# Hybrid conv and state-space block on 8 cores: the mix stage's weights in units of 2 MB instead of 4 MB, row sum joined half by half, one store of the output

### What does this kernel compute?

```python
h = rmsnorm(x, norm_mix_pre)
proj = h @ w_in                                  # 2048 x (2048 + 1024 + 2048 + 16)
c_a, c_g, z, xbc, dt_raw = split(proj)
u = silu(layernorm(conv31(c_a * sigmoid(c_g))))  # causal, depthwise
xs, b, c = split(silu(conv4(xbc)))               # causal, depthwise
y = ssd_chunked(xs, softplus(dt_raw + bias), a_head, b, c) + xs * d
y = group_rmsnorm(y * silu(z)) * ssd_norm_w
x = x + rmsnorm(concat([u, y]) @ w_out, norm_mix_post)
h = rmsnorm(x, norm_ffn_pre)
x = x + rmsnorm((silu(h @ w_gate) * (h @ w_up)) @ w_down, norm_ffn_post)
```

### What does the change do?

The units of glu, c and z become 2 MB: one slot, one transfer of 128 rows of 16 KB, half as many columns of the contraction in each. There are 8, 2 and 4 of them instead of 4, 1 and 2. MIX_ORDER has one block followed by two glu units, four times, instead of two blocks followed by two glu units of twice the size. With no wide unit in the mix stage no slot is passed over, and each 2 MB is given back when it has been multiplied. From w_out on the stream has the form that it had. The extra products that were tied to half of a wide unit are tied to the unit of the same number.

At the end TensorE waits for each half's sum ahead of that half's product, not for both ahead of the first. The output is made by one instruction of 512 columns and stored by one transfer from SyncE's queue.

```diff
-GLU_K = WIDE // (2 * DC)
+GLU_K = STEP // (2 * DC)
...
-MIX_ORDER = ([u for i in range(GLU_UNITS // 2) for u in (("block", 2 * i), ("block", 2 * i + 1), ("glu", 2 * i), ("glu", 2 * i + 1))]
+MIX_ORDER = ([u for i in range(GLU_UNITS // 2) for u in (("block", i), ("glu", 2 * i), ("glu", 2 * i + 1))]
...
-        stream = [({"glu": w_glu, "c": w_c, "block": w_blocks, "z": w_z}[kind][n], STEP if kind == "block" else WIDE)
-                  for kind, n in MIX_ORDER]
+        stream = [({"glu": w_glu, "c": w_c, "block": w_blocks, "z": w_z}[kind][n], STEP) for kind, n in MIX_ORDER]
...
-            sp.dma_start(out[:, 0:RW // 2], h_row[:, 0:RW // 2]).then_inc(stored, 16)
-            sp.wait_ge(stored, 16 * 2)
+            sp.dma_start(out, h_row[:, :]).then_inc(stored, 16)
+            sp.wait_ge(stored, 16)
...
-            act.wait_ge(out_made, 2)
-            act.dma_start(out[:, RW // 2:RW], h_row[:, RW // 2:RW]).then_inc(stored, 16)
...
-            for part in range(2):
-                at = slice(part * RW // 2, (part + 1) * RW // 2)
-                dve.scalar_tensor_tensor(h_row[:, at], scaled[:, at], inv, x_res[:, at], ALU.mult, ALU.add).then_inc(out_made, 1)
+            dve.scalar_tensor_tensor(h_row[:, :], scaled[:, :], inv, x_res[:, :], ALU.mult, ALU.add).then_inc(out_made, 1)
...
-                w = unit(AT["glu", n // 2], n % 2).rearrange("p (k g b j c) -> p k g b j c", k=GLU_K // 2, g=2, b=NB, j=NT)
-                for i in range(GLU_K // 2):
-                    k = GLU_K // 2 * n + i
+                w = unit(AT["glu", n]).rearrange("p (k g b j c) -> p k g b j c", k=GLU_K, g=2, b=NB, j=NT)
+                for i in range(GLU_K):
+                    k = GLU_K * n + i
...
-                if n % 2:
-                    last.then_inc(multiplied, 1)
+                last.then_inc(multiplied, 1)
...
-                pe.wait_ge(sums_squared, n + parts)
                 for i in range(parts):
+                    pe.wait_ge(sums_squared, n + i + 1)
```

More of the change, by code:

```diff
@@ L58 @@
 FLIGHT = 3
-GLU_K = WIDE // (2 * DC)
+GLU_K = STEP // (2 * DC)
 GLU_UNITS = KC // GLU_K
-C_K = WIDE // (GROUPS * P)
+C_K = STEP // (GROUPS * P)
 C_UNITS = KC // C_K
@@ L65 @@
 XS_UNITS = SB // 2
-Z_K = WIDE // DS
+Z_K = STEP // DS
 Z_UNITS = KC // Z_K
@@ L75 @@
 AT = {unit: n for n, unit in enumerate(MIX_ORDER)}
-MIX_STEPS = [step for kind, n in MIX_ORDER for step in ([(kind, n)] if kind == "block" else [(kind, 2 * n), (kind, 2 * n + 1)])]
 PASS_K = [min(KC, WIDE // (2 * TILES * w)) for _, w in PASSES]
@@ L779, in glu_unit @@
                                                  start=(k == 0), stop=(k == KC - 1))
-                if n % 2:
-                    last.then_inc(multiplied, 1)
+                last.then_inc(multiplied, 1)
             def c_unit(n):
-                w = unit(AT["c", n // 2], n % 2).rearrange("p (k j c) -> p k j c", k=C_K // 2, j=NT)
-                for i in range(C_K // 2):
-                    k = C_K // 2 * n + i
+                w = unit(AT["c", n]).rearrange("p (k j c) -> p k j c", k=C_K, j=NT)
+                for i in range(C_K):
+                    k = C_K * n + i
                     for j in range(NT):
@@ L851, in z_unit @@
             def z_unit(n):
-                w = unit(AT["z", n // 2], n % 2).rearrange("p (k c) -> p k c", k=Z_K // 2)
-                for i in range(Z_K // 2):
-                    k = Z_K // 2 * n + i
+                w = unit(AT["z", n]).rearrange("p (k c) -> p k c", k=Z_K)
+                for i in range(Z_K):
+                    k = Z_K * n + i
                     for j in range(TILES):
@@ L869, in _ @@
             do_unit = {"glu": glu_unit, "c": c_unit, "block": column_blocks, "z": z_unit}
-            for kind, n in MIX_STEPS:
+            for kind, n in MIX_ORDER:
                 if (kind, n) == ("c", 0):
@@ L884, in _ @@
                     near_turn(glu_row, BANK // P, GLUT_BANK, glu_turned)
-                elif (kind, n) == ("c", 2 * C_UNITS - 1):
+                elif (kind, n) == ("c", C_UNITS - 1):
                     pe.wait_ge(near_taken, 1)
@@ L895, in _ @@
                     xs_turn(2)
-                elif (kind, n) == ("z", 2 * Z_UNITS - 1):
+                elif (kind, n) == ("z", Z_UNITS - 1):
                     pe.wait_ge(u_biased, 1)
```

### What did one profiled run look like?

How to read it: one execution, slowest core, us unless ns; L and a number is a source line. 1 busy time by engine, 2 the same in 40 slices (tenths; PEclk the granted TensorE clock), 3 DMA queues, 4 the chain that set the end, 5 groups by cost and what they waited for, 6 DMA issues and landing times.

```text
span 604.3 us, 5668 instructions; the slowest of 8 cores (597.3 to 604.3 us)
## 1 busy us (share of the span) xinstructions
PE 366.3 (61%) x2541; PEld 184.0 (30%) x2541; DVE 63.7 (11%) x117; ACT 54.3 (9%) x107; POOL 5.5 (1%) x26
## 2 busy tenths in 40 slices
PE   2899999999955533554355334545545434544365
PEld 2775585587611101110111001111112212222132
DVE  1340211376300100000000000000000000000001
ACT  4150312121410200000000000000000100000000
POOL 3000000000000000000000000000000000000000
PEclk9999999999986767777776777677676687676767
DMA  8999998999999999999999999999999999999994
GB/s 263 344 347 324 343 346 300 313 301 351 342 337 338 349 335 338 343 344 347 334 341 335 343 347 335 346 340 328 356 339 342 335 341 346 336 346 346 347 322 158
DMA packets 9823, 200.49 MB, mean 332 GB/s; under 512 B 1732, under 2 KB 2244, under 8 KB 2632
## 3 DMA queue, kind: packets, MB, share of 16 engines
q1 hardware_dynamic: 9360, 199.50, 97.4%
q10 hardware_dynamic: 440, 0.64, 0.4%
HBM read 199.87 MB, written 0.26 MB: 331 GB/s over the span
## 4 chain that ended last, share of the span: by engine, by line
DMA 83%; PE 15%; ACT 1%; DVE 0%; issue 0%; SPq 0%; DVEq 0%
DMA ring<-in_w_ffn 45%; DMA ring<-in_w_down 21%; PE ps L802 9%; DMA ring<-in_w_out 6%; DMA ring<-in_w_blocks 4%; PE ps L778 3%; DMA ring<-in_w_z 3%; DMA ring<-in_w_last 2%; DMA x_rows<-in_x_win 2%; DMA ring<-in_w_end 1%; PE ps L746 0%; ACT xs_t L373 0%; PE ps L755 0%; PE ps L877 0%; DVE x_rows L521 0%
## 5 line engine op out<-in xcount | busy, mean ns | idle before, releaser
L982 PE MATMUL ps<-ring,h_t 128*32 128x512 f32 (+1 forms) x768 | 128.3, 835 | 133.9 <-DMA ring<-in_w_ffn 133.1
L920 PE MATMUL ps<-ring,hid_t 128*32 128x256 f32 x704 | 63.1, 532 | 67.9 <-DMA ring<-in_w_down 65.3
L982 PEld LDWEIGHTS ps<-ring,h_t 128*32 128x32 f32 x768 | 35.3, 155 | 224.9 <-issue 223.8
L802 PE MATMUL ps<-x_t,ring 128*128 128x256 f32 x384 | 84.6, 380 | 0.0
L802 PEld LDWEIGHTS ps<-x_t,ring 128*128 128x128 f32 x384 | 72.4, 190 | 11.5 <-issue 2.0
L920 PEld LDWEIGHTS ps<-ring,hid_t 128*32 128x32 f32 x704 | 31.5, 150 | 99.1 <-issue 90.5
L709 DVE TENSOR_TENSOR hidden<-ps,silu_gate 128x512 f32<-128x512 f32 (+1 forms) x3 | 1.9, 647 | 261.4 <-PE ps L982 261.4
L778 PE MATMUL ps<-ring,x_t 128*64 128x512 f32 x128 | 28.1, 595 | 0.0
L503 ACT ACTIVATE silu_gate<-ps 128x512 f32<-128x512 f32 (+1 forms) x3 | 1.7, 563 | 237.7 <-PE ps L982 237.7
L920 PE MATMUL ps<-ring,y_t 128*32 128x512 f32 x64 | 12.5, 954 | 13.3 <-DMA ring<-in_w_out 13.3
L600 DVE SCALAR_TENSOR_TENSOR xs_t<-x_pad,par,xs_t 128x256 f32<-128x256 f32 x24 | 11.6, 484 | 36.8 <-ACT x_pad L406 36.2
(11 more groups left out here) (149 smaller groups left out, 144.9 us busy)
## 6 DMA issues: line engine op xcount, KB each, us to landing
ring<-in_w_ffn SPq DMA_DIRECT2D x32, 2048.0 KB, 18.5
ring<-in_w_down SPq DMA_DIRECT2D x20, 2048.0 KB, 18.4
ring<-in_w_ffn SPq DMA_DIRECT2D x16, 1536.0 KB, 13.8
ring<-in_w_glu SPq DMA_DIRECT2D x8, 2048.0 KB, 18.5
ring<-in_w_out SPq DMA_DIRECT2D x8, 2048.0 KB, 18.2
ring<-in_w_blocks SPq DMA_DIRECT2D x6, 2048.0 KB, 18.8
ring<-in_w_z SPq DMA_DIRECT2D x4, 2048.0 KB, 16.2
ring<-in_w_c SPq DMA_DIRECT2D x2, 2048.0 KB, 19.0
```

The lines of the kernel that those rows point to most:

```text
L802: last = pe.matmul(ps[:, block_bank(m), 0:WIN], w[:, b, k, :], x_t[:, k, :], start=(k == 0), stop=(k == KC - 1))
L920: last = pe.matmul(tile(bank, j)[:, 0:width], chunk, w[:, i, j, b, :], start=(first and i == 0), stop=(final and i == len(chunks) - 1))
L982: last = pe.matmul(tile(pass_banks(i)[g], j)[:, 0:width], h_t[:, k, :], w[:, g, j, :], start=(k == 0), stop=(k == KC - 1))
```

### How fast was the old version?

| What | us |
|---|---|
| Median of 3 runs | 607.22 |
| The three runs | 606.05, 607.22, 626.47 |
| The profiled execution: its time | 606.05 |
| The same execution: span of the slowest core, first to last instruction | 604.3 |
| Spans of the 8 cores in it | 597.3 to 604.3 |

### What was predicted before the run?

The prediction took a 200 MB weight stream as the bound, shortened only at pauses, slow stretches or behind its last byte. Sum: 606.05 - 3.5 (stall) + 0 (order) + 0 (form) - 0.4 (end) = 602.15, forecast 602.2, range 599 to 607.

### Faster or slower?

New time over old: 0.9954, so close to no change.

| | before | after |
|---|---|---|
| Median of all runs, us | 607.09 (7 runs) | 602.59 (7 runs) |
| Profiled execution, us | 606.05 | 602.11 |
| Span of the slowest core in it, us | 604.3 (core 3) | 600.4 (core 1) |
| Spans of the 8 cores, us | 597.3 to 604.3 | 595.8 to 600.4 |

The ratio of after to before is 0.9954 with a 95% interval of 0.9932 to 0.9975: 2.8 us less, between 1.5 and 4.1. The two profiled executions differ by 3.94 us, which is the sum's 3.9; executions of one kernel scatter by about 1 us, so a match this close is luck.

The account below looks back on a forecast made before the run.

Parts of the forecast that it names:

- The pause and its price: Mix stage, ahead of z: slots given back earlier close the stream's stall, worth 3.5 us, between 2.5 and 4.7.
- When z's first transfer is issued: SyncE's queue in the mix stage: near 94 us after the change, not 105.
- Two other signs: Mix stage: no SyncE wait for TensorE over 3 us; windows from 100 to 120 us at 335 GB/s or more everywhere.
- the upper bound: Stall up to w_out's last unit: 4.7 us, by rates from 90 to 140 us and by landing times (186.4 against 191.10).
- The slow window from 120 to 130 us: Core 3's stream at 298 GB/s, 1.3 us: afterwards 342 if it belonged to the pause, about 300 if to work beside it.
- No wait left on paper: Mix stage to w_out: by the layout each transfer's slot is free when due; waits of 1 or 2 us cost nothing.
- The order: Mix stage: one block then two glu units, four times, costs 0, as TensorE's queue of landed units covers it.
- The form: 14 mix-stage transfers become 128 rows of 16 KB: taken as 0, between +1.4 and -2.9 us.
- Rival B: Mix-stage transfers: full-height rows are slower when all have them, 0.54 us on each of 14; 609.7 us, chance 0.06.
- rival C: Mix-stage transfers: the same full-height form is faster, -2.9 us; 599.3 us, chance 0.12.
- The end: Behind the last weights: earlier first product -0.5, one output instruction -0.13, single store +0.2; sum -0.4 us, between -0.6 and 0.
- Rival A: Stream across cores: supply is shared, so closing the pause returns only the mean loss, 2.0 us; 603.7 us, chance 0.22.

Follow-up runs that it names:

- pause_long: The changed kernel with z's first transfer held until TensorE has finished c, a longer pause on all cores; 1.0229 of the kernel before.
- pause: The changed kernel with one wait put back: z's first transfer is held until TensorE has finished the fourth block; 0.9985 of the kernel before.
- z_small: The kernel before with z alone in units of 2 MB, so no slot is passed over; glu, c, order and end unchanged; 0.9958 of the kernel before.
- mix_only: The changed kernel with the edits of its end undone, so the change's mix stage alone; 0.9937 of the kernel before.
- form_only: The kernel before with wide units of the mix stage loaded as two column halves over all 128 rows; 0.9986 of the kernel before.
- tail_only: The kernel before with the change's end alone, its mix stage as it was; 0.9998 of the kernel before.
- before_flight4: The kernel before with four transfers in flight instead of three and nothing else; 0.9988 of the kernel before.
- old_order: The changed kernel in the earlier order, two blocks then four glu units of 2 MB, twice; 0.9931 of the kernel before.

### Why was the prediction right, and where it was not?

**What bounds the kernel: shown.** The chain is 98% transfers once the pause is closed, and pause_long shows that time lost by the stream is lost to the end.

**The pause and its price.** The cause was named rightly: z's first transfer waited for a slot because slot 7 was passed over and the third wide glu unit ended at 104.6 us. pause and z_small show it from both sides. The size, 3.5 us, was a choice between 2.5 and 4.7. The profiled executions moved by 3.9 us, 3.3 of it up to the last landing on the slowest core and 0.6 behind it; the timed ratios give 2.8 (1.5 to 4.1) in all, pause against mix_only 2.9. Less 0.1 to 0.3 for the end, the stall was worth 2.5 to 2.9 us in the timed runs: the term was somewhat large, inside its bounds and their interval. The 602.11 us of the one execution, 0.1 from the forecast, show no more than that.

**When z's first transfer is issued: missed by 2.7 us.** I said near 94 us; it is 96.72 on core 1 and 96.0 on the mean core. It waits for a landing, as I had it, but the stream runs a little slower than 6.17 us a transfer (next paragraph). Two other signs were missed narrowly: one wait of 3.3 us where I allowed 3, and three cores (4, 5 and 6) below 335 GB/s from 110 to 120 us, the lowest at 326.

**What the upper bound rested on: mis-sized.** I took the time from landing to landing from a median of 18.5 us, 6.17 each, and put w_out's last unit at 186.4 us. On the mean core a transfer of the changed kernel takes 6.22 us from the first block to w_out's end, and TensorE starts on that unit at 189.05, just outside the 186.4 to 189 that I named. That the two views both gave 4.7 was no confirmation: both compared one unlucky core with an undisturbed rate. The wait ahead of w_out (12.5 us) had no price of its own in the sum and no reason for that; it turned out to have none.

**The slow window from 120 to 130 us.** I kept back 1.2 of 4.7 us because I couldn't tell whether it belonged to the pause. It stands at 331 to 344 GB/s on the eight cores after, with the same load on VectorE and TensorE, so it wasn't the work beside it. form_only and pause, each with the pause and with full-height rows, have 328 and 325 there as the mean of the cores' windows; before, tail_only and before_flight4, with even and odd rows in z as well, have 310, 306 and 305; z_small, with no pause but glu and c in the old form, 329; after 337, and the other six without a pause 335 to 342. Both seem to take part; how the form acts only behind a pause, and not in w_out, wasn't settled.

**No wait left on paper: nearly.** Waits of 3.3 and 2.1 us are left on core 1, covered as worked out. The order was worth nothing in the times (old_order), TensorE never waited for weights in the mix stage, and c began at 111.66.

**The form: 0, as taken,** for 16 KB rows. Rival B (slower) and rival C (faster) are both out: form_only lies at 0.9986, and the price of B would have made it 1.012.

**The end:** 0.3 us at the lower clock and 0.1 at the higher instead of 0.4. I took the products' 1.01 us from a core at 0.50 and treated it as the price on every core; on after's core 1, also at 0.50 there, they gave 0.4 instead of 0.5. The one store lands 2.0 us after its issue where each half took 1.8.

**Rival A, the shared supply, fits the traces as a mechanism** and I set it too far apart from the forecast. Its price, 2.0 us for the stall and 2.4 in all, lies as well inside the measured 1.5 to 4.1 as the forecast's 3.9, and nearer to the middle, 2.8. Where one core pauses, another draws more: the highest window from 105 to 110 us is 383 GB/s in before, 416 in tail_only, 410 in form_only and 390 in pause, and 354 in after. Yet over 105 to 115 us the two cores of a pair (0 and 1, 2 and 3, and so on) together average at most 690 GB/s in before and tail_only, about twice 342 (684). The gain on the mean of the spans is 3.1 us (601.4 to 598.3), on the slowest 3.9: with the 1.8 and 1.9 us of all executions, the pause costs the mean core some 2 us and throws some cores back further, and it is the last core that is timed. So both readings hold in part, and the runs don't separate them. The Trainium skill (HBM Reference, Specifications) has two cores share one stack's bandwidth of about 716 GB/s; cores 0 and 1 of the kernel pause, as an example, draw 216 and 390 GB/s from 105 to 110 us, and where all draw, each has about 342:

```profile
core 0: us, PE busy (x) PEld busy (x) DVE busy (x) ACT busy (x) POOL busy (x), PEclk, DMA share, GB/s
...
105.00:110.00 5.00, 5.00 (x26) 1.71 (x24) 1.45 (x3) 2.32 (x4) 0.00 (x0) 1.00 0.78 216
...
core 1: us, PE busy (x) PEld busy (x) DVE busy (x) ACT busy (x) POOL busy (x), PEclk, DMA share, GB/s
...
105.00:110.00 5.00, 5.00 (x26) 1.72 (x24) 1.46 (x3) 1.82 (x3) 0.00 (x0) 1.00 0.98 390
```

Each core's times count from its own start, and the traces don't tell how these starts stand to each other, so such windows are alike in the program, and not surely at the same instant; that the extra rate is what the neighbour leaves is the likely reading, not shown.

### What carries over to other kernels?

In a stream that runs through a ring, look for the issue whose wait for a slot outlasts all but one of the transfers in flight beside it. The length of the wait alone doesn't tell: 16.7 us ahead of z cost the kernel, 12.5 ahead of w_out and 9.1 in z_small had no price that shows. Alignment of wide units can cost a slot at exactly that place, and making one kind of unit narrow was as good here as changing them all. Price such a pause on all cores: the slowest core of one execution overstates what the mean loses, but it is the slowest that is timed.

### What did the runs show of the hardware that I had not expected?

Loading 1.5 MB as 128 rows of 12 KB instead of 64 rows of 24 KB took 4.72 us instead of 4.57 from landing to landing (75.5 and 73.2 us for 16), while for 2 MB, 128 rows of 16 KB and 64 of 32 KB were alike. And single cores drew well above their usual 342 GB/s for 5 us about the time of a pause: 416 from 105 to 110 us in tail_only, and on core 3 of it, beside core 2's 43, 452 in the next window, a third more:

```profile
110.00:115.00 5.00, 5.00 (x48) 3.15 (x46) 1.10 (x2) 1.12 (x2) 0.00 (x0) 1.00 1.09 452
```
